# Windowed-attention mixer: softmax denominators of three dilation patterns summed on VectorE, two value tiles to a PSUM bank

### Which function is being tuned?

```python
B_PATTERNS = ((128, 1), (512, 4), (2048, 16))
...
for g, (window, dilation) in enumerate(B_PATTERNS):
    o_g, lse_g = dilated_band_attention(qb[:, :, g], kb[:, :, g], vb[:, :, g],
                                        dilation, window // (2 * dilation))
    outs.append(o_g)
    lses.append(lse_g)
wts = jax.nn.softmax(jnp.stack(lses, axis=0), axis=0)      # denominator weights (G,B,S,H)
ob = jnp.sum(wts[..., None].astype(x.dtype) * jnp.stack(outs, axis=0), axis=0)
yb = ob.reshape(B, S, B_WIDTH) * jax.nn.silu(gb)            # (B, S, B_WIDTH)
pb = jnp.einsum('bsc,cd->bsd', yb, w_branch_b[l])
```

### What does the change do?

The masked probabilities of all three patterns are added on VectorE into one fp32 array `accB` over the keys' partitions, in query order; after the third pattern it is split into a bf16 high part and a bf16 rest, and the epilogue multiplies both with the ones matrix into a bank, from which the logarithm reads. The ones products per tile are gone. Value sums of two query tiles share a bank of dilation 1 and 4 and leave it in one VectorE instruction. The sums live in the `gain` buffer, so the load of the final norm's gain comes after the mixer.

```diff
+        accB = gain[:, 0:1024]
+        hiB = gain[:, 1024:1536].bitcast(BF16)
+        loB = gain[:, 1536:2048].bitcast(BF16)
...
+        def attB_sum():
...
+            for n in range(12):
+                hs, g = iters[n]
+                for qq in range(2 if g == 2 else 4):
+                    yield from ge(("PB", n, qq), 1)
...
+                    if g == 0:
+                        TT(accB[:, 256 * qq:256 * qq + 256], P_[:, 0:256], P_[:, 256:512], ALU.add, [pk], ["accB"])
+                    elif g == 1:
+                        av = accB.rearrange("p (i r) -> p r i", r=4)[:, qq, :]
+                        TT(av, P_[:, 0:256], av, ALU.add, [pk, "accB"], ["accB"])
+                        yield
+                        TT(av, P_[:, 256:512], av, ALU.add, [pk, "accB"], ["accB"])
+                    else:
+                        av = accB.rearrange("p (i r) -> p r i", r=16)[:, 8 * qq:8 * qq + 8, :]
+                        TT(av, P_.rearrange("p (r i) -> p r i", r=8), av, ALU.add, [pk, "accB"], ["accB"])
+                    p_used(("B", n, qq), p)
+                    yield
+                if g == 2:
+                    for s in range(2):
+                        sl = slice(512 * s, 512 * (s + 1))
+                        CP(hiB[:, sl], accB[:, sl], ["accB"], ["hiB"])
+                        yield
+                        TT(loB[:, sl], accB[:, sl], hiB[:, sl], ALU.subtract, ["accB", "hiB"], ["loB"])
+                        yield
+                    X.bump("hlB")
...
         def attB_PV():
...
-                    ob = yield from X.alloc("O")
+                    if g == 2 or qq % 2 == 0:
+                        ob = yield from X.alloc("O")
...
-                        lb = yield from X.alloc("O")
-                        MM(pb[lb][:], ones_bf, P_, True, True, ["ones", pk], [PS(lb)])
...
-                    MM(pb[ob][:, 256:512], ones_bf, P_[:, 256:512], True, False, ["ones", pk], [PS(ob)], inc=False)
-                    MM(pb[ob][:, 256:512], ones_bf, P_[:, 0:256], False, True, ["ones", pk], [PS(ob)])
-                    X.free("pb", p)
+                    o_ = pb[ob][:, 256 * (qq % 2):256 * (qq % 2) + 256]
...
+                    p_used(("B", n, qq), p)
...
                     if g == 0:
                         yield from ge("epB", hs)
-                        CP(UL[:, :, qq * 256:(qq + 1) * 256], src, [PS(ob)], ["UL"])
+                        CP(U[:, 256 * qq - 256:256 * qq + 256], pb[ob][:], [PS(ob)], ["UL"])
...
                     def epi(hs=hs):
+                        yield from ge("hlB", hs + 1)
                         for s in range(2):
                             sl = slice(512 * s, 512 * (s + 1))
-                            ACT(L[:, sl], L[:, sl], AF.Ln, ["UL"], [("Lr", s)])
+                            lb = yield from X.alloc("O")
+                            MM(pb[lb][:], ones_bf, hiB[:, sl], True, False, ["ones", "hiB"], [PS(lb)], inc=False)
+                            MM(pb[lb][:], ones_bf, loB[:, sl], False, True, ["ones", "loB"], [PS(lb)])
                             yield
-                            ACT(L[:, sl], L[:, sl], AF.Exp, [("Lr", s)], [("Lr", s)], scale=-1.0)
+                            ACT(L[:, sl], pb[lb][:], AF.Ln, [PS(lb)], [("L", s)])
+                            X.free("O", lb)
+                            yield
+                            ACT(L[:, sl], L[:, sl], AF.Exp, [("L", s)], [("L", s)], scale=-1.0)
                             yield
```

More of the change, by code:

```diff
@@ L973, in build_nc @@
         qTs = [ab(5120, 5632), ab(5632, 6144)]
-        UL = af(6144, 8192).rearrange("p (a n) -> p a n", a=2)
+        accB = gain[:, 0:1024]
+        hiB = gain[:, 1024:1536].bitcast(BF16)
+        loB = gain[:, 1536:2048].bitcast(BF16)
+        GKEYS = [("pbuf", i) for i in range(4, 8)] + ["acc", "hiP", "loP"]
         U = af(6144, 7168)
@@ L1147, in attB_S @@
             X.pools["pb"] = list(range(4))
-            S.alias("UL", [("sga", a, s) for a in range(2) for s in range(2)])
+            for k_ in ("UL", ("L", 0), ("L", 1)):
+                S.alias(k_, [("sga", a, s) for a in range(2) for s in range(2)])
             for s in range(2):
@@ L1185, in attB_S @@
                 yield
+        def attB_sum():
+            yield from ge("E_done", 16)
+            for k_ in ("accB", "hiB", "loB"):
+                S.alias(k_, GKEYS)
+            yield
[3 more added lines that the diff above has]
+                    yield from ge(("PB", n, qq), 1)
+                    p = X.get(("PB", n, qq)) - 1
+                    P_, pk = pbufs[p], ("pbuf", p)
+                    if g == 0:
[18 more added lines that the diff above has]
+                    X.bump("hlB")
+                    yield
         def attB_PV():
@@ L1193, in attB_PV @@
                 yield from ge("trans", n + 1)
+                ob = None
                 for qq in range(2 if g == 2 else 4):
-                    ob = yield from X.alloc("O")
+                    if g == 2 or qq % 2 == 0:
+                        ob = yield from X.alloc("O")
                     yield from ge(("PB", n, qq), 1)
@@ L1203, in attB_PV @@
                                P_[:, 64 * r:64 * r + 64], True, True, [vkey, pk], [PS(ob)], inc=(r == 7))
-                        X.later(partial(at_add, 0.25))
+                        p_used(("B", n, qq), p)
+                        X.later(partial(at_add, 0.5))
                         yield
-                        lb = yield from X.alloc("O")
-                        MM(pb[lb][:], ones_bf, P_, True, True, ["ones", pk], [PS(lb)])
-                        X.free("pb", p)
-                        X.later(partial(at_add, 0.25))
+                        av = U.rearrange("p (i r) -> p r i", r=16)[:, 8 * qq:8 * qq + 8, :]
@@ L1210, in attB_PV @@
+                        TT(av, pb[ob][:].rearrange("p (r i) -> p r i", r=8), av, ALU.add, [PS(ob), "UL"], ["UL"])
+                        X.free("O", ob)
                         yield
[L1211 to L1215, removed]
@@ L1216, in attB_PV @@
                         continue
                     vc = 2 * qq if g == 0 else 3 * qq
-                    MM(pb[ob][:, 0:256], vtok[:, (vc + 1) * 128:(vc + 2) * 128], P_[:, 256:512], True, False, [vkey, pk], [PS(ob)], inc=False)
-                    MM(pb[ob][:, 0:128], vtok[:, vc * 128:(vc + 1) * 128], P_[:, 0:128], False, False, [vkey, pk], [PS(ob)], inc=False)
-                    MM(pb[ob][:, 128:256], vtok[:, (vc + 2) * 128:(vc + 3) * 128], P_[:, 128:256], False, True, [vkey, pk], [PS(ob)], inc=False)
@@ L1221, in attB_PV @@
-                    MM(pb[ob][:, 256:512], ones_bf, P_[:, 256:512], True, False, ["ones", pk], [PS(ob)], inc=False)
-                    MM(pb[ob][:, 256:512], ones_bf, P_[:, 0:256], False, True, ["ones", pk], [PS(ob)])
-                    X.free("pb", p)
+                    o_ = pb[ob][:, 256 * (qq % 2):256 * (qq % 2) + 256]
+                    MM(o_, vtok[:, (vc + 1) * 128:(vc + 2) * 128], P_[:, 256:512], True, False, [vkey, pk], [PS(ob)], inc=False)
+                    MM(o_[:, 0:128], vtok[:, vc * 128:(vc + 1) * 128], P_[:, 0:128], False, False, [vkey, pk], [PS(ob)], inc=False)
@@ L1224, in attB_PV @@
+                    MM(o_[:, 128:256], vtok[:, (vc + 2) * 128:(vc + 3) * 128], P_[:, 128:256], False, True, [vkey, pk], [PS(ob)])
+                    p_used(("B", n, qq), p)
                     X.later(partial(at_add, 0.25))
                     yield
-                    src = pb[ob][:].rearrange("p (a n) -> p a n", a=2)
+                    if qq % 2 == 0:
+                        continue
                     if g == 0:
                         yield from ge("epB", hs)
-                        CP(UL[:, :, qq * 256:(qq + 1) * 256], src, [PS(ob)], ["UL"])
+                        CP(U[:, 256 * qq - 256:256 * qq + 256], pb[ob][:], [PS(ob)], ["UL"])
@@ L1230, in attB_PV @@
                     else:
-                        av = UL.rearrange("p a (i r) -> p a r i", r=4)[:, :, qq, :]
-                        TT(av, src, av, ALU.add, [PS(ob), "UL"], ["UL"])
+                        av = U.rearrange("p (i r) -> p r i", r=4)[:, qq - 1:qq + 1, :]
+                        TT(av, pb[ob][:].rearrange("p (r i) -> p r i", r=2), av, ALU.add, [PS(ob), "UL"], ["UL"])
                     X.free("O", ob)
@@ L1246, in epi @@
                             sl = slice(512 * s, 512 * (s + 1))
-                            TT(U[:, sl], U[:, sl], L[:, sl], ALU.mult, ["UL", ("Lr", s)], [("Lr", s)])
+                            TT(U[:, sl], U[:, sl], L[:, sl], ALU.mult, ["UL", ("L", s)], [("Lr", s)])
                             yield
@@ L1323, in big_alias @@
                 S.alias(("wb", cb, q), wbk[cb])
-        BKEYS = [(a, j) for a in ("kT", "vtok", "qT") for j in range(2)] + ["vTst", "UL"]
+        BKEYS = [(a, j) for a in ("kT", "vtok", "qT") for j in range(2)] + ["vTst", "UL", ("L", 0), ("L", 1)]
```

(6 more changed lines are left out.)

### What did one profiled run look like?

One profiled execution on the slowest core, in us unless ns is written; L12 is line 12 of the kernel. 1 busy time (PEld: TensorE's weight loads), 2 busy tenths in 40 slices (PEclk: granted clock), 3 DMA queues, 4 the chain that ended last, 5 costly groups with the idle time before them and its releaser, 6 DMA issues.

```text
span 1171.5 us, 18014 instructions; the slowest of 8 cores (1163.4 to 1171.5 us)
## 1 busy us (share of the span) xinstructions
PE 1131.8 (97%) x6052; PEld 563.5 (48%) x6052; DVE 625.4 (53%) x980; ACT 518.3 (44%) x914; POOL 81.1 (7%) x166
## 2 busy tenths in 40 slices
PE   3799999999999999999999999999999999999996
PEld 1668444444444545554554454444444444444443
DVE  4779878888886655663655555521212122122155
ACT  4675688888886544543543544411111111111232
POOL 1000100000000000000000000011111111010000
PEclk9999999999999999999999999999999999999999
DMA  7982711222232423423432420155656645449533
GB/s 186 251 262 37 126 35 22 36 37 37 37 73 37 90 37 57 70 42 51 71 55 37 73 46 5 19 90 94 117 88 115 100 71 87 74 89 246 130 145 144
DMA packets 28761, 100.16 MB, mean 86 GB/s; under 512 B 3168, under 2 KB 7280, under 8 KB 25600
## 3 DMA queue, kind: packets, MB, share of 16 engines
q0 software_dynamic: 20400, 63.34, 32.8%
q1 hardware_dynamic: 8272, 35.67, 9.1%
HBM read 153.87 MB, written 8.39 MB: 139 GB/s over the span
## 4 chain that ended last, share of the span: by engine, by line
PE 91%; DMA 5%; DVE 1%; ACT 1%; issue 1%; ACTq 0%; DVEq 0%; POOLq 0%; SPq 0%
PE pb L244 91%; DMA s_wsl<-w_in 2%; DVE s_gain L244 1%; DMA s_ybT<-xt 1%; DMA s_hT<-xt 1%; DMA s_yaT<-xt 1%; DMA s_arena<-xt 1%; ACT s_arena L244 0%; DVE s_arena L244 0%; ACT s_gain L244 0%; DVE s_yaT L244 0%; ACT s_wsl L244 0%; ACT s_stat L244 0%; ACTq L1482 0%; DVEq L242 0%
## 5 line engine op out<-in xcount | busy, mean ns | idle before, releaser
L244 PE MATMUL pb<-s_hT,s_wsl 128*128 128x512 bf16 (+2 forms) x3584 | 749.3, 362 | 3.2 <-DVE s_hT L244 1.9
L244 PEld LDWEIGHTS pb<-s_hT,s_wsl 128*128 128x128 bf16 x3584 | 341.8, 98 | 361.0 <-issue 10.2
L244 ACT ACTIVATE s_arena<-pb 128x512 bf16<-128x512 f32 (+6 forms) x472 | 262.5, 573 | 248.6 <-PE pb L244 184.2
L244 DVE TENSOR_TENSOR s_arena<-pb,s_arena 128x512 f32<-128x512 f32 x112 | 89.2, 797 | 291.2 <-PE pb L244 284.9
L244 ACT ACTIVATE s_arena<-pb,s_mb 128x512 f32<-128x512 f32 x64 | 43.8, 687 | 246.2 <-PE pb L244 246.2
L244 PE MATMUL pb<-s_arena 128*128 128x512 bf16 (+3 forms) x704 | 138.2, 308 | 0.0
L244 DVE TENSOR_TENSOR s_arena<-s_arena 64x512 bf16<-64x512 f32 (+2 forms) x128 | 100.6, 786 | 19.8 <-ACT s_arena L244 12.5
L244 POOL DMA_DIRECT2D s_wsl<-w_in x92 | 48.9, 532 | 842.4 <-PE pb L244 762.2
L244 DVE TENSOR_TENSOR s_arena<-s_arena,s_rope 128x512 f32<-128x512 f32 (+3 forms) x136 | 89.8, 661 | 3.8
L244 PEld LDWEIGHTS pb<-s_arena 128*128 128x128 bf16 x704 | 60.1, 98 | 54.3 <-issue 2.8
L244 DVE TENSOR_TENSOR s_gain<-s_gain 128x512 f32<-128x512 f32 x96 | 66.3, 691 | 19.5 <-ACT s_gain L244 9.6
(11 more groups left out here) (77 smaller groups left out, 643.8 us busy)
## 6 DMA issues: line engine op xcount, KB each, us to landing
s_wsl<-w_in POOLq DMA_DIRECT2D x92, 512.0 KB, 5.1
y<-s_arena SPq DMA_DIRECT2D x14, 512.0 KB, 3.0
s_yaT<-xt SPq DMA_DIRECT2D x6, 1024.0 KB, 9.8
s_arena<-xt SPq DMA_DIRECT2D x4, 1024.0 KB, 17.3
s_wsl<-wba POOLq DMA_DIRECT2D x16, 256.0 KB, 4.0
s_hT<-xr SPq DMA_DIRECT2D x4, 1024.0 KB, 16.0
s_hT<-wout POOLq DMA_DIRECT2D x8, 512.0 KB, 33.4
s_ybT<-xt SPq DMA_DIRECT2D x2, 1024.0 KB, 16.1
```

What stands on the lines that cost most here:

```text
L244: ins = getattr(engine, fn[0])(**fn[1])
```

### What were the times without the change?

| | before |
|---|---|
| time, median of 3 (us) | 1170.87 (1170.75 to 1171.92) |
| time of the profiled execution (us) | 1173.17 |
| its span on the slowest core (us) | 1171.5 |
| TensorE busy (us, share of span) | 1131.8 (97%) |
| VectorE busy | 625.4 (53%) |
| ScalarE busy | 518.3 (44%) |
| GpSimd busy | 81.1 (7%) |
| chain that ended last: TensorE / DMA | 91% / 5% |

### What did the forecast say?

TensorE was taken to bound the kernel where the change acts: 5.2 us off it, less 2 us of new idle time at the end, leaves about 3 us. Forecast 1167.5 us, range 1164.5 to 1171.0.

### What happened to the run time?

The edit hardly moved the run time (-0.39%).

The changed kernel takes 1166.44 us (median of 6 runs, 1165.70 to 1167.58) against 1170.91 for the kernel before (6 runs beside it): a ratio of 0.9961 with a 95% interval of 0.9951 to 0.9972, 4.5 us less. Runs in which the cores of one die show a lower granted clock (0.81 to 0.97) and a longer time are left out of every time and ratio here.

What follows compares the result with a forecast made beforehand.

Steps and rivals of the forecast that it cites:

- the columns from one pair of ones products: TensorE, mixer: one tile's two ones products cost 0.22 us in the trace, so ten tiles cost 2.2 us a slot.
- The sum of 5.2 us off TensorE: TensorE, four head slots: ones products removed less those added, about 1.3 us a slot, 5.2 us in all.
- more work for VectorE costs nothing in the middle: VectorE, middle of the mixer: some 3 to 5 us more a slot fits into its idle time.
- The 797 ns set for an eviction: VectorE, each head slot: six evictions of 797 ns go, counted against the added adds, casts and subtractions.
- the shared bank brings next to nothing of itself: Mixer: no own gain was set for bank sharing; VectorE's changes cost nothing unless they delay the mixer's last link.
- the loss at the end: Last head slot: casts, subtractions (2.2 us) and ones products (0.44 us) precede the logarithm; 2 us new idle time charged.
- 0.3 us of idle time at the end of the mixer: TensorE, mixer's end: idle only 0.3 us of 20, so the last epilogue just keeps up with its covering merge products.
- The way to the other side: Each head slot: next slot's first copy waits for the epilogue, 2.6 us a slot, 10.4 in all, 1176 us; slower: 0.09.

### Why was the prediction right, and which term was off?

**The main cause: 12,288 columns of TensorE in a stage that TensorE alone bounds.** Per head slot the ones products of ten tiles, 5,120 columns, went, and four products of 512 came, 2,048 columns; over four slots 12,288 fewer. At TensorE's full 2.4 GHz, which the granted clock of 1.00 in the mixer shows, that is 5.12 us. In the long runs of 512-column products the starts are 215.8 ns apart (36 products from 746.00 to 753.77 us), which is 2.5 ns over the columns' own 213.3; the same 2.5 ns is found at 256, 128 and 64 columns when the starts of the mixer's products are subtracted from each other. With 56 products fewer that is another 0.14 us, 5.26 in all. Measured in mixer B, on each of eight cores: 392.0 us before, 387.7 after, 4.3 us less. The starts of all products in it, subtracted from each other on the slowest core, leave nothing else: 2,339 products with 925,696 columns before and 2,283 with 913,408 after account for 391.55 and 386.29 us, and waits for the remaining 0.47 and 1.43. With only 0.47 us of waits before, freer banks or fewer evictions could have brought no more than that. In the whole kernel it is 4.5 us less, with nothing changed behind the mixer (406.7 us in both).

The Trainium skill, TensorE: Matmul & The Clock Gate, gives N/2.4 GHz plus about 2.5 ns as the distance of products at full clock, in the section "Wait — 56ns, not 53.3ns?", and the trace agrees with 215.8 ns at 512 columns. Its section "Back-to-back issue gap" says that a stream of weight loads and products runs at about 131 ns a product of 512 columns; here every product has its own weight load and the distance is 215.8 ns, so the measurement decides against that figure.

**That the prediction counted the columns from one pair of ones products (0.22 us a tile) was right.** The sum of 5.2 us off TensorE came out as 5.26.

**That more work for VectorE costs nothing in the middle was right.** It was put at 3 to 5 us a slot; VectorE is busy 14.9 us longer in all, 3.7 a slot, and from 500 to 600 us TensorE is still busy for all of the 100 us, with VectorE at 61.04. That 3.7 lies in the range is in part luck. The 797 ns set for an eviction are a mean over both mixers; the 16 strided ones that went took 1.06 us each ((89.2 - 72.3) / 16), and the new strided adds 626 and 1063 ns. By durations VectorE gains 11.0 us a slot and loses 5.6, which is 5.4; the busy time grew by less because neighbouring instructions overlap (one starts at 742.43 while the one before it ends at 742.51).

**That the shared bank brings next to nothing of itself was implied and is shown.** With a bank per tile again, and so twice as many evictions of half the size in those rounds, the changed kernel took 1166.96 us (0.9966 of the time before, 0.9953 to 0.9978) and its mixer 387.8 us against 387.7. With sharing alone and the ones products left on TensorE it took 1170.33 us (0.9996, 0.9985 to 1.0007) and its mixer 392.0.

**The term that was off is the loss at the end, put at 2 us of new idle time: it measured 0.7, and had another cause.** The prediction took 0.3 us of idle time at the end of the mixer as a sign that the last epilogue just keeps up with the merge products that cover it, so that a longer one would stick out. The timelines say otherwise. Before, that idle time was the last ones product waiting for one of two PSUM banks, which VectorE was emptying; the epilogue's output was complete 8.8 us before TensorE first read it, and after the change it still is 8.0 us early. What did grow is the wait for a bank. The first pair of the new ones products stands behind only four merge products, and VectorE frees a bank with its first add of value sums, which now comes behind the last slot's sums and splits; the pair's inputs were ready 1.8 us before it started. From the end of those four products (742.27 + 4 x 0.216 = 743.13) to the start of the pair (744.28) TensorE loses 1.15 us; at the old place it lost 0.47 (749.07 less 748.60, the end of the eight small products). Another 0.23 us is lost in the mixer's first round, where six value products take 0.67 us for 1,024 columns, and 0.07 at the ends of two slots. In the first round an add into the new sum now stands on VectorE between the masks of the first and the second tile; with a bank per tile again, where that tile's products stand later, this loss is gone and one of 0.40 us appears at one slot's end, so it too hangs on the order of products. No run isolated its cause. In all the waits grew from 0.47 to 1.43 us, by 0.96, and 5.26 less 0.96 is the 4.3 measured. That the forecast came within 1.1 us of the measured time is so in part luck: the wait that it charged for did not occur, and a smaller one of another kind stood in its place.

Two runs bear on this. With the low part of the split left out, so that eight products of 512 columns and their subtractions are gone, the wait that the profile lists as 0.98 us shrank to 0.17; the kernel took 1164.40 us and the mixer 385.4: 1.7 us by columns, and the rest of the 2.2 by waits. With the last two pairs of ones products put 8 and 20 merge products further back, the wait for VectorE vanished, but a merge product then waited 0.84 us for the bank that the logarithm was reading, by what released it, and the mixer took 387.5 to 387.6. In that run too the first product that needs the epilogue's output did not wait. What stays open is whether some order of those few products loses neither.

**The way to the other side, a stall of 2.6 us a slot because the next slot's first copy waits for the longer epilogue, did not occur.** Between 370 and 800 us the profile lists one wait of TensorE, of 1.0 us, at the end of the last slot (0.3 before). At the ends of the other slots the starts show at most 0.04 us lost.

### What carries over to other kernels?

Where one engine is busy without a gap, price a change by that engine's own unit (here 12,288 columns at 2.4 GHz, 5.1 us), and move work to an engine with idle time even if it costs that engine three times as much (14.9 us of VectorE bought 4.3 us). Before charging a longer tail, look up when its output is ready and when it is first read: the distance of the two (here 8 us) is the cover, and a small idle time nearby may belong to another wait. And where a scheduler fixes the order ahead of time, a moved product can wait for its input at one place and hold a bank at another.

### What did the runs show of the hardware that was not expected?

A strided fp32 sum is dear on VectorE. An add of a bf16 tile of 512 columns into an fp32 sum takes 691 ns when the sum is contiguous (mixer A's) and 1063 ns when it is written and read at a stride of 16 elements (dilation 16). At 256 columns the add of dilation 4, which reads and writes the sum at a stride of four elements, takes 626 ns, and the contiguous add of dilation 1, which only writes it, 413. The Trainium skill, SBUF — State Buffer, section "Door 1: The DMA port swizzle (why `[64,N]` ≈ `[32,N]`)", says that SBUF has lines of 16 bytes and that accesses which leave the line each time pay for it; at these strides each element is on another line, and the traces agree at a stride of 16. At a stride of four the two adds also differ in what they read, and no run here varied the stride alone.
